# One PSUM bank pair for the chunk updates of a GLA state, eight-column state reads, and a clamp on VectorE ahead of a square root

## The edit

Four edits. The second half of every chunk's outer products goes to bank 6, so TensorE waits for VectorE's state update (`s_done`) ahead of the next key transposes, no longer ahead of the projection tile, and no longer waits for a free pair. After the last chunk the wait for the state update moves ahead of the last projection tile. The state read of a running sequence streams the 8 columns of that sequence in place of all 64 of `q_dec`, the results of both sequences of a pair lie interleaved in bank 4, and VectorE adds them in one instruction. The square root's argument, until now with a bias of 2^-100 on ScalarE, is instead clamped from below at 2^-100 by one more VectorE instruction over 128x592, behind a wait for the one before it.

```diff
-    def chunk_bank(c, hp):
-
-        return 7 - hp if c == CT - 1 or not hp else 2 * ((N_R + R_FIRST + c + 1) % 2)
@@ TensorE, chunks
                 if c:
-                    pe.wait_ge(k_nat_done, c)
+                    pe.wait_ge(s_done, 2 * c)
                 for h in range(HEADS):
                     last = nc.tensor.transpose(ps[0:w, 6, h * P:(h + 1) * P], qk[:, HEADS + h, c * P:c * P + w],
                                                idt[:, :])
                 last.then_inc(kT_done, 1)
-                if c:
-                    pe.wait_ge(s_done, 2 * c)
                 if c in R_AT:
                     tile(N_R + R_FIRST + R_AT.index(c))
...
                 pe.wait_ge(k_nat_done, c + 1)
-                n = N_R + R_FIRST + c + 1
-                pe.wait_ge(pair_free[n % 2], n // 2 + 1)
                 for hp in range(2):
                     for h in (2 * hp, 2 * hp + 1):
-                        last = nc.tensor.matmul(ps[:, chunk_bank(c, hp), (h % 2) * DV:(h % 2 + 1) * DV],
+                        last = nc.tensor.matmul(ps[:, 7 - hp, (h % 2) * DV:(h % 2 + 1) * DV],
...
             pe.wait_ge(o_copied, CT)
+            pe.wait_ge(s_done, 2 * CT)
             tile(N_R + KT - 1)
-            pe.wait_ge(s_done, 2 * CT)
             pe.wait_ge(rgw_in, 16 * 2)
@@ TensorE, state reads
                         for g in range(2 * HEADS):
                             h, d = g // 2, g % 2
-                            t0 = g * NSEQ * DEC
-                            last = nc.tensor.matmul(ps[:, 4 + s % 2, t0:t0 + NSEQ * DEC],
-                                                    st_s[s % SB][:, h, d * P:(d + 1) * P], q_dec[:, h, :],
-                                                    start=True, stop=True)
+                            t0 = (2 * g + s % 2) * DEC
+                            last = nc.tensor.matmul(ps[:, 4, t0:t0 + DEC], st_s[s % SB][:, h, d * P:(d + 1) * P],
+                                                    q_dec[:, h, s * DEC:(s + 1) * DEC], start=True, stop=True)
@@ ScalarE, blocks
-                A(rr[b2][:, :], rr[b2][:, :], ACT.Sqrt, bias=tiny).then_inc(sq2_done, 1)
+                A(rr[b2][:, :], rr[b2][:, :], ACT.Sqrt).then_inc(sq2_done, 1)
@@ VectorE, chunks
                         last = V.scalar_tensor_tensor(st_p[:, h, :], st_p[:, h, :], end_cum[:, h, c:c + 1],
-                                                      ps[:, chunk_bank(c, hp), (h % 2) * DV:(h % 2 + 1) * DV],
-                                                      ALU.mult, ALU.add)
+                                                      ps[:, 7 - hp, (h % 2) * DV:(h % 2 + 1) * DV], ALU.mult, ALU.add)
@@ VectorE, addition of the state reads
                 dve.wait_ge(si_done, k + 1)
-                for s in (2 * k, 2 * k + 1):
-                    mine = slice(s * DEC, (s + 1) * DEC)
-                    rows = o[:, :, TP:][:, :, mine]
-                    last = V.tensor_tensor(
-                        rows, rows, ps[:, 4 + s % 2, :].rearrange("p (g t) -> p g t", t=NSEQ * DEC)[:, :, mine], ALU.add)
-                last.then_inc(oi_added, 1)
+                t0 = TP + 2 * k * DEC
+                V.tensor_tensor(o[:, :, t0:t0 + 2 * DEC], o[:, :, t0:t0 + 2 * DEC],
+                                ps[:, 4, 0:4 * HEADS * DEC].rearrange("p (g t) -> p g t", t=2 * DEC), ALU.add
+                                ).then_inc(oi_added, 1)
@@ VectorE, blocks
-                V.scalar_tensor_tensor(r_[:, :], hh[:, :], 1.0, r_[:, :], ALU.add, ALU.mult).then_inc(w2_done, 1)
+                link(V.scalar_tensor_tensor(r_[:, :], hh[:, :], 1.0, r_[:, :], ALU.add, ALU.mult))
+                V.tensor_scalar(r_[:, :], r_[:, :], 2.0 ** -100, None, ALU.max).then_inc(w2_done, 1)
```

More of the change, by code:

```diff
@@ L833, in _ @@
             epsc = small[:, 40:41]
-            tiny = small[:, 41:42]
             def norm(r, raw):
@@ L1178, in _ @@
             V.memset(small[:, 40:41], EPS)
-            V.memset(small[:, 41:42], 2.0 ** -100)
             V.memset(ones[:, :], 1.0).then_inc(ones_set, 1)
```

## The program it belongs to

```python
def rglru(x, h0, wa, ba, wx, bx, lam):
    ...
    log_a = -RG_C * r * jax.nn.softplus(-lam.astype(F32))
    a = jnp.exp(log_a)
    u = jnp.sqrt(-jnp.expm1(2.0 * log_a)) * (i * xf)
    ...
def gla_scan(q, k, v, g, S0, front):
    ...
    def step(S, inp):
        qc, kc, vc, gc = inp
        b = jnp.cumsum(gc, axis=1)
        o = jnp.einsum('bthk,bhkv->bthv', qc * jnp.exp(b), S)
        decay = jnp.exp(jnp.where(causal, b[:, :, None] - b[:, None], -jnp.inf))
        A = jnp.einsum('btshk,bshk->bths', qc[:, :, None] * decay, kc)
        o = o + jnp.einsum('bths,bshv->bthv', A, vc)
        bl = b[:, -1]
        S = jnp.exp(bl)[..., None] * S + jnp.einsum('bshk,bshv->bhkv', kc * jnp.exp(bl[:, None] - b), vc)
        return S, o
```

## Where the time went without the edit

| what | before |
|---|---|
| device time, median of 3 runs | 2269.45 us (2269.39 to 2269.72) |
| the profiled execution's own time | 2269.72 us |
| its span in the profile | 2267.9 us |
| TensorE matmul busy | 2220.2 us (98%) |
| VectorE busy | 1480.8 us (65%) |
| ScalarE busy | 650.6 us (29%) |
| GpSimd busy | 1237.7 us (55%) |
| mean granted TensorE clock | 0.991 |
| chain of waits that ended last | TensorE 91%, VectorE 5% |
| 302 to 378 us (chunks): TensorE, VectorE, ScalarE busy | 71.20, 22.49, 13.91 of 76.00 us |
| 378 to 475 us (blocks with sequences): the same | 96.52, 61.52, 54.54 of 97.00 us |
| 475 to 535 us (later blocks): the same | 60.00, 50.26, 42.85 of 60.00 us |

### Profiler output for the unedited kernel

One profiled execution on the slowest core, in us unless ns is written; L12 is line 12 of the kernel. 1 busy time (PEld: TensorE's weight loads), 2 busy tenths in 40 slices (PEclk: granted clock), 3 DMA queues, 4 the chain that ended last, 5 costly groups with the idle time before them and its releaser, 6 DMA issues.

```text
span 2267.9 us, 39562 instructions
## 1 busy us (share of the span) xinstructions
PE 2220.2 (98%) x14908; PEld 2152.9 (95%) x14908; DVE 1480.8 (65%) x3516; ACT 650.6 (29%) x815; POOL 1237.7 (55%) x929
## 2 busy tenths in 40 slices
PE   8999999999999999999999999999999999999997
PEld 7899999999999999999999999999999999999996
DVE  6431743686765476878888887421367787777777
ACT  3211423563111011223222232322333333333322
POOL 4444342354555456577787877772136565656551
PEclk9999999999999999999999999999999999999998
DMA  6345354647998756774444444444698989898973
GB/s 211 105 144 162 113 161 155 202 149 255 298 327 283 240 161 210 213 214 131 131 131 130 131 131 130 126 130 128 246 344 307 340 304 341 295 348 299 343 229 124
DMA packets 294803, 477.54 MB, mean 211 GB/s; under 512 B 32928, under 2 KB 206112, under 8 KB 292400
## 3 DMA queue, kind: packets, MB, share of 16 engines
q1 hardware_dynamic: 203008, 285.84, 39.8%
q10 hardware_dynamic: 54832, 123.04, 14.7%
q0 software_dynamic: 36864, 67.45, 8.9%
HBM read 394.59 MB, written 148.75 MB: 240 GB/s over the span
## 4 chain that ended last, share of the span: by engine, by line
PE 91%; DVE 5%; DMA 1%; ACT 1%; issue 1%; ACTq 0%; DVEq 0%; SPq 0%; POOL 0%; POOLq 0%
PE ps L523 59%; PE ps L781 26%; PE ps L625 1%; DMA sr<-sig_scratch 1%; PE ps L737 1%; PE ps L679 1%; PE ps L701 1%; DVE rstd L1489 0%; PE ps L691 0%; PE ps L652 0%; PE ps L562 0%; PE ps L586 0%; DVE h_lo L1196 0%; DVE attn L1294 0%; DVE zed L1283 0%
## 5 line engine op out<-in xcount | busy, mean ns | idle before, releaser
L1576 DVE TENSOR_TENSOR w_lo<-w_raw,w_hi 128x1024 fp32r<-128x1024 f32 x242 | 296.6, 1225 | 394.5 <-ACT w_hi L1063 393.8
L468 POOL DMA_INDIRECT gate_table<-g_sum,g_idx x384 | 417.7, 1088 | 151.7 <-issue 128.8
L1063 ACT ACTIVATE w_hi<-w_raw 128x1024 fp32r<-128x1024 f32 x242 | 256.5, 1060 | 816.1 <-PE ps L523 522.7
L523 PE MATMUL ps<-n_lo,w_hi 128*128 128x288 f32 x2048 | 438.5, 294 | 0.0
L523 PE MATMUL ps<-n_hi,w_lo 128*128 128x288 f32 x2048 | 435.9, 294 | 0.0
L523 PE MATMUL ps<-n_hi,w_hi 128*128 128x288 f32 x2048 | 435.1, 293 | 0.3 <-POOL w_lo L450 0.3
L447 POOL TENSOR_SCALAR w_hi<-w_raw 128x1024 fp32r<-128x1024 f32 x110 | 128.6, 1169 | 473.1 <-issue 353.3
L781 PE MATMUL ps<-c_hi,w_lo 128*128 128x448 f32 x1024 | 371.7, 363 | 0.0
L781 PE MATMUL ps<-c_lo,w_hi 128*128 128x448 f32 x1024 | 371.1, 362 | 0.0
L781 PE MATMUL ps<-c_hi,w_hi 128*128 128x448 f32 x1024 | 368.9, 360 | 1.0 <-issue 0.8
L523 PEld LDWEIGHTS ps<-n_hi,w_lo 128*128 128x128 f32 x2048 | 329.5, 187 | 0.0
(11 more groups left out here) (282 smaller groups left out, 3196.9 us busy)
## 6 DMA issues: line engine op xcount, KB each, us to landing
value_rows<-in_down SPq DMA_DIRECT2D x128, 512.0 KB
w_raw<-in_up SPq DMA_DIRECT2D x128, 512.0 KB
w_raw<-in_down SPq DMA_DIRECT2D x128, 512.0 KB
w_raw<-in_trunk SPq DMA_DIRECT2D x96, 512.0 KB
act_scratch<-ast ACTq DMA_DIRECT2D x128, 288.0 KB, 2.2
gate_table<-zeros SPq DMA_DIRECT2D x32, 896.0 KB, 8.2
c_act<-act_scratch ACTq DMA_DIRECT2D x16, 1792.0 KB, 17.0
c_gate<-gate_table ACTq DMA_DIRECT2D x16, 1792.0 KB, 22.2
```

Source lines behind the costliest of these rows:

```text
L468: nc.gpsimd.indirect_dma_start(g_cells, bass.IndirectOffsetOnAxis(ap=idx, axis=0), gate, None).then_inc(scattered, 16)
L523: last = nc.tensor.matmul(ps[:, 2 * p + a, 0:w], wt[:, k, :], act[:, k, t0 + a * w:t0 + (a + 1) * w], start=k == 0 and part == 0, stop=k = ...
L1063: A(w_hi[j % 2][:, :, :], w_raw[j][:, :, :], ACT.Copy).then_inc(d_hi_done, 1)
L1576: V.tensor_tensor(w_lo[j % 2][:, :, :], w_raw[j][:, :, :], f(w_hi[j % 2][:, :, :]), ALU.subtract).then_inc(d_lo_done, 1)
```

## Forecast, written ahead of the run

TensorE was taken to bound the stretch of the state updates, idling only where it waits for VectorE. Hand-overs 2.2, last-tile wait 1.1 and clamp 0.6 summed to +3.9 us, 2273.4 us; range 2270.5 to 2277.5 us.

## On the chip

Run time went up by 0.69%.

| | before | after |
|---|---|---|
| device time, median | 2269.59 us (2269.39 to 2270.82, 4 runs) | 2285.36 us (2284.66 to 2286.72, 4 runs) |
| ratio after / before, 95% interval | | 1.0069 [1.0051, 1.0087] |
| the profiled execution's own time, and its span | 2269.72 us, 2267.9 us | 2287.42 us, 2285.6 us |
| mean granted TensorE clock | 0.991 | 0.983 |
| first gate matmuls begin | 378.67 us | 382.95 us |

The account below looks back on a forecast made before the run.

Parts of the forecast that it names:

- 8 columns save about nothing: State reads: the weight load sets the matmuls' pace, 0.115 us each at 64 columns, 0.11 us at 16; about no gain.
- The rival that was named: State reads: 8-column matmuls run at half the present pace, 7.4 us saved, ending at 2266 us; no separate chance given.
- The chunk hand-over: Between chunks: transposes start only where the tile starts now; TensorE loses about 0.55 us at four hand-overs, 2.2 us.
- the new wait behind the fifth chunk: Ahead of the last projection tile: TensorE waits for VectorE's second half, about 1.1 us exposed with the hand-over.
- The clamp: Eight blocks: an added VectorE instruction of about 0.55 us each, mostly hidden in VectorE's waits; 0.6 us allowed.
- Nothing later makes up what it loses: Stage of the state updates: TensorE bounds it, and time it loses there is not regained later in the kernel.

## Afterwards

### Why the forecast of +3.9 us was wrong

**The main cause.** The change cost 15.8 us (2285.36 us against 2269.59). The state reads that stream 8 columns in place of 64 make TensorE's granted clock fall from 2.4 to 1.2 GHz in each of the four blocks that hold them, and everything behind runs slower until it rises again. With that one edit made alone, the kernel took 2284.52 us against 2269.1 us, and the four blocks were 25.0, 26.7, 26.6 and 25.0 us long at mean clocks of 0.86, 0.81, 0.81 and 0.86; before they were 21.7 to 22.4 us long at 1.00. The changed kernel shows the same four lengths. About 34 us at the lower level cost 15.6 us, near to half. Nearly all of these matmuls are wide ones, and they show the lower clock almost in full: the 288-column pairs of a tile began 0.48 us apart at the lower level and 0.26 to 0.27 us apart at the upper one, and the 16 outer products behind the first reads took 6.13 us in place of 3.67. With the reads alone put back to 64 columns and the rest of the change kept, the clock in the blocks was 1.00 again and the kernel took 2273.03 us against 2269.44, 3.6 us more (1.6 to 5.9 by the interval). What the forecast had added up, 3.9 us, was the price of this rest.

**The step that failed: "8 columns save about nothing".** The prediction put the narrower reads at nothing in the sum, since it found their pace set by the weight load, and took the clock as given. As far as the reads themselves go, this was right: the 32 instructions that read the states of a block's two sequences took 3.68 us at 64 columns, and in the first block 3.65 at 32 and 3.64 at 8. The Trainium skill, "TensorE: Matmul & The Clock Gate", section "Back-to-back issue gap", says that in a stream of weight loads and matmuls both set the pace. The trace agrees in that columns alone do not set it: an eighth of the columns gave 1%. What was missed is the price of the clock, 15.6 us: an instruction that takes the same time with fewer columns can lower the clock for the work of others. The profile of the kernel before had a warning. In the last chunk a row of matmuls of 16 and 80 columns ends at 367.1 us, outer products with 16 rows follow, and from 367.7 us the clock stood at 0.50 for some 7 us; 357 to 378 us stood at 0.84 while TensorE was busy 20.87 of 21.00 us. Two stretches of it, in the kernel before:

```profile
366.00:368.00 2.00, 2.00 (x15) 1.91 (x14) 0.00 (x0) 0.70 (x1) 1.39 (x1) 0.91 0.37 130
368.00:370.00 2.00, 2.00 (x6) 1.33 (x4) 0.87 (x2) 0.00 (x0) 0.00 (x0) 0.50 0.71 193
```

The prediction used 16-column rows of this very stretch (365.97 to 366.87 us), for their pace, which was a reading at the upper level, and did not ask what the clock did behind them.

**The busy share did not show it.** In the changed kernel TensorE was busy 25.02 of the 25.02 us of the first block, waiting for nothing, and the clock fell all the same. The Trainium skill, "TensorE: Matmul & The Clock Gate", section "What's actually happening", says that a monitor sets the clock by how busy the engine has been, and its section "HAM oscillation — how this bites in real kernels" tells of an engine that falls back while it waits for a DMA. Here no wait preceded the falls; where "busy" is read off the profile's busy share, the measurement differs from that rule, and the measurement decides.

**The rival that was named** was that narrow reads run at twice the pace and end the kernel at 2266 us. It had the price of the reads in view and not that of the clock; a block's 32 reads gained 0.05 us at most.

**The chunk hand-over: right in kind, too large.** The prediction said that transposes which can start only when the state update is done cost their own time, 0.55 us, at each of four hand-overs. What they delay the next tile by is 0.41 us from start to start, and a chunk took 13.40 us in place of 13.00. It put the new wait behind the fifth chunk, ahead of the last tile, at 1.1 us. With the whole chunk part and the clamp, but the reads at 64 columns, the time from the first transposes to the first gate matmuls grew by 2.1 us (74.21 against 72.07), not by 3.3; that leaves about 2.1 - 1.6 = 0.5 us for this wait, although the trace shows TensorE idle there for 1.01 us. The traces hold a reason that fits, which no run tested: in both the clock was at 0.50 for 6.8 us around this place, and with the wait the idle 1.01 us fell inside that stretch, where TensorE does about half its work, so it lost about 0.5 us of work at the upper level. The eight outer products ahead of the wait took 2.18 us where they took 3.30 before, as the clock fell later in their row. Timed alone, the chunk part came to 1.0012 [1.0001, 1.0023].

**The clamp: about right.** It was put at 0.6 us. With the clamp alone the blocks took 1.1 us more in the trace (132.92 us against 131.82), 0.5 us of that in one wait for the addition of the state reads, and the measured time did not move (1.0002 [0.9991, 1.0013]). The instruction was forecast at 0.55 us; it took 0.47 us at its shortest, but 1.2 us in the median. In the changed kernel it adds nothing to the blocks (147.43 us with it, 147.42 with the narrow reads alone), where TensorE, slower, no longer waits for the addition.

**"Nothing later makes up what it loses": not quite.** The changed kernel was 19.9 us late at the last gate matmuls and 17.7 us late at the end of the profiled execution. Between them TensorE's waits for VectorE's products `mix` came to 2.8 us in place of 5.8. They also came to 2.4 us with the clamp alone, where the blocks were only 1.1 us longer, so it is not shown that the lateness of the blocks took the wait away.

**What stays open.** 32 columns cost as much as 8 (2285.86 us), and 8-column reads with other matmuls set between them as much (2285.9 us), so it isn't that they stood in one row of 3.6 us. Where between 32 and 64 columns the falls begin, and what it is in the narrow reads that brings them on, was not determined, nor whether the 80-row outer products next to the reads have a part in it.

### What to carry to other kernels

Columns that are streamed but not needed can be free, and even pay. Where the pace of matmuls does not change with their columns, as here from 64 down to 8, cutting columns saves nothing by itself; so before cutting them look at the granted clock in the stretch behind matmuls of such a width, not at the busy share. When a busy TensorE grows slower, count its instructions and read the granted clock of the same stretch in both traces: the same 154 matmuls in 25.0 us at 0.86 against 21.7 us at 1.00 name the cause in one line. And time edits that come in one change one by one: here one of four, meant to leave out work, carried nearly all of the loss.

### What the runs showed of the hardware

- The granted clock fell to its lower level behind 32 narrow matmuls of 3.6 us in a kernel that kept TensorE busy without a break: over the four blocks 34.1 us at the lower level at 8 and at 32 columns, none at 64. With the 32 set apart in two rows of 16 it was 37.5 us.
- A fall reaches far beyond the 3.6 us that brought it on: each of the four blocks spent 6.8 or 10.2 us at the lower level, most of it in 256- and 288-column matmuls.
- The pace of float32 matmuls that each load 128x128 weights was 0.114 to 0.115 us an instruction at 8, 32 and 64 columns, at the upper level.
- The same VectorE instruction (tensor_scalar, 128x592) took from 0.47 to 2.55 us, with a median of 1.19 us in the run with the clamp alone. In the first four blocks of the changed kernel it was long when it began during one of GpSimd's weight splits and ended just behind it: begun at 393.65 us it took 2.50 us, beside a split from 393.07 to 395.82 us; begun at 443.99 and 470.59 us it took 1.19 us, beside splits that ended at 444.85 and 471.46 us. Begun at 421.23 us, 0.7 us after a split had ended, it took 0.47 us.
